# First modulation tables of a streaming encoder step: conditioning vectors as the stationary operand, rows of the weight as the stream

## The edit

The ring now takes, for the first sixteen units, half a block of rows: 128 rows of w_ada times 1024 columns, so that each partition receives one piece of 4 KB. The conditioning vectors, padded with zeros from 9 to 32 columns, are the stationary operand, and the weight rows stream past, 512 columns at a time. The four parts of 512 columns go to four strips of 32 partitions of one PSUM bank, each summed over the eight blocks of rows. Both tables are complete only after the last unit. VectorE then copies the 128x512 result, TensorE turns it in four transposes, and VectorE adds the bias into the two tables. The other four tables are made as before.

```diff
+    MOD_ROWS, MOD_PARTS = 32, 4
-        condT = sb("condT", [P, DC, N_COND])
+        condT = sb("condT", [P, DC, MOD_ROWS])
+        mod_rows = sb("mod_rows", [P, 512])
+            def load_ada_rows(a):
+                k, half = a // 2, a % 2
+                if a >= ADA:
+                    sp.wait_ge(s["ada_used"], a - ADA + 1)
+                sp.dma_start(ada[:, a % ADA].rearrange("p k c -> p (k c)"),
+                             IN["w_ada"][0, k * P:(k + 1) * P, half * D:(half + 1) * D]).then_inc(ada_loaded[a % ADA], 16)
...
             for a in range(2 * DC):
-                load_ada(a)
+                load_ada_rows(a)
...
+            def ada_first(a):
+                k, half = a // 2, a % 2
+                pe.wait_ge(ada_loaded[a % ADA], 16 * (a // ADA + 1))
+                columns = ada[:, a % ADA].rearrange("p k c -> p (k c)")
+                for q in range(2):
+                    part = half * 2 + q
+                    last = pe.matmul(ps_F[part * MOD_ROWS:(part + 1) * MOD_ROWS, 0, :], condT[:, k, :],
+                                     columns[:, q * 512:(q + 1) * 512], start=(k == 0), stop=(k == DC - 1))
+                last.then_inc(s["ada_used"], 1)
+
+            def turn_mod():
+                pe.wait_ge(s["mod_rows_ready"], 1)
+                for i in range(4):
+                    last = pe.transpose(ps_B[:, 4, i * P:(i + 1) * P], mod_rows[:, i * P:(i + 1) * P], K["ident"][:])
+                last.then_inc(s["mod_turned"], 1)
...
             for a in range(2 * DC):
-                ada_columns(a, 4 + a // DC)
+                ada_first(a)
                 if a == 12:
                     pe.wait_ge(s["taps_ready"], 1)
                     turn(0, 0)
                     turn(0, 1)
+            turn_mod()
             pe.wait_ge(s["modulated"], 1)
             turn(0, 2)
...
+            def keep_first(j):
+                dve.wait_ge(s["mod_turned"], 1)
+                by_half = lambda v: v.rearrange("p (h i) c -> p h i c", h=2)
+                turned = ps_B[:, 4, :].rearrange("p (i h c) -> p h i c", i=4, h=MOD_PARTS)[:, 2 * j:2 * j + 2, :, 0:N_COND]
+                bias = biasT[:, j * DC:(j + 1) * DC].rearrange("p (h i) -> p h i", h=2).unsqueeze(3)
+                dve.tensor_tensor(by_half(K["modT"][:, j]), turned, bias.to_broadcast([P, 2, 4, N_COND]), ALU.add
+                                  ).then_inc(s["mod_ready"], 1)
...
-            dve.tensor_copy(condT[:].rearrange("p k c -> p (k c)"), ps_B[:, 2, 0:DC * N_COND]).then_inc(s["cond_ready"], 1)
+            dve.memset(condT[:], 0.0)
+            dve.drain()
+            dve.tensor_copy(condT[:, :, 0:N_COND], ps_B[:, 2, 0:DC * N_COND].rearrange("p (k c) -> p k c", c=N_COND)
+                            ).then_inc(s["cond_ready"], 1)
...
-            keep_columns(0, 4, DC)
-            keep_columns(1, 5, 2 * DC)
+            dve.wait_ge(s["ada_used"], 2 * DC)
+            dve.tensor_copy(mod_rows[:], ps_F[:, 0, :]).then_inc(s["mod_rows_ready"], 1)
+            keep_first(0)
+            keep_first(1)
```

More of the change, by code:

```diff
@@ L200, in stage_front @@
         s = signals(nc, ctx, "front", "rows_loaded x_loaded cond_loaded bias_loaded gate_bias_loaded lnrow_loaded x0_stored "
-                             "silu_done taps_ps taps_ready cond_ps cond_ready ada_used mod_ready gate_added gate_ps "
+                             "silu_done taps_ps taps_ready cond_ps cond_ready ada_used mod_rows_ready mod_turned mod_ready gate_added gate_ps "
                              "gate_copied stats_done rstd_done x0_ready turned modulated h_high_ready hT_ready "
@@ L220, in _ @@
             w_ada = IN["w_ada"][0].rearrange("(k p) n -> p k n", p=P)
+            def load_ada_rows(a):
[4 more added lines that the diff above has]
+                             IN["w_ada"][0, k * P:(k + 1) * P, half * D:(half + 1) * D]).then_inc(ada_loaded[a % ADA], 16)
             def load_ada(a):
                 c0 = KINDS[a // DC] * D + a % DC * P
-                if a >= ADA:
-                    sp.wait_ge(s["ada_used"], a - ADA + 1)
+                sp.wait_ge(s["ada_used"], a - ADA + 1)
                 sp.dma_start(ada[:, a % ADA], w_ada[:, :, c0:c0 + P]).then_inc(ada_loaded[a % ADA], 16)
@@ L360, in ada_columns @@
                     last = pe.matmul(ps_B[:, bank, a % DC * N_COND:(a % DC + 1) * N_COND], ada[:, a % ADA, k, :],
-                                     condT[:, k, :], start=(k == 0), stop=(k == DC - 1))
+                                     condT[:, k, 0:N_COND], start=(k == 0), stop=(k == DC - 1))
                 last.then_inc(s["ada_used"], 1)
+            def ada_first(a):
[12 more added lines that the diff above has]
+                last.then_inc(s["mod_turned"], 1)
             def ada_rows(a, bank):
@@ L367, in ada_rows @@
                 for k in range(DC):
-                    last = pe.matmul(ps_B[0:N_COND, bank, q * P:(q + 1) * P], condT[:, k, :], ada[:, a % ADA, k, :],
+                    last = pe.matmul(ps_B[0:N_COND, bank, q * P:(q + 1) * P], condT[:, k, 0:N_COND], ada[:, a % ADA, k, :],
                                      start=(k == 0), stop=(k == DC - 1))
```

## The computation

```python
xp = layer_norm(x_prompt, ln_in_g, ln_in_b)             # (1, 2048, 1024); xs likewise (8, 16, 1024)
mod = (silu(c) @ w_ada + b_ada)[:, None, :]             # c: 1 prompt row + 8 sample rows, w_ada: 1024 x 6144
sh_m, sc_m, g_m, sh_f, sc_f, g_f = split(mod, 6, axis=-1)   # six tables of 1024 per conditioning row
h = x * (1 + sc_m) + sh_m                               # needs the first two tables
proj = h @ w_in                                         # 1024 x 2956
...                                                     # three mixers, w_out, LayerNorm, gated FFN, LayerNorm
```

## Where the time went without the edit

| | us |
|---|---|
| time, median of 3 runs (3574.36 to 3576.32) | 3576.2 |
| span of the profiled execution (its own time is not given beside it) | 3574.7 |
| TensorE matmul busy, whole span | 3344.8 (94%) |
| VectorE / ScalarE / GpSimd busy | 2050.0 / 1436.2 / 432.5 |
| TensorE busy from 0 to 86 us | 64.3 of 86 |
| TensorE busy from 86 to 520 us | 432.8 of 434 |
| ScalarE waits for the second table, until 70.7 us | 17.8 |
| TensorE waits from then for the first modulated tile split, until 84.0 us | 8.4 |
| VectorE copy of 128x512 out of PSUM (line 643), one | 0.68 |

### One profiled run, no edit

One profiled execution on the slowest core, in us unless ns is written; L12 is line 12 of the kernel. 1 busy time (PEld: TensorE's weight loads), 2 busy tenths in 40 slices (PEclk: granted clock), 3 DMA queues, 4 the chain that ended last, 5 costly groups with the idle time before them and its releaser, 6 DMA issues. The chain is left out here.

```text
span 3574.7 us, 64277 instructions
## 1 busy us (share of the span) xinstructions
PE 3344.8 (94%) x25969; PEld 2901.0 (81%) x25969; DVE 2050.0 (57%) x3391; ACT 1436.2 (40%) x2774; POOL 432.5 (12%) x664
## 2 busy tenths in 40 slices
PE   7999999976899996999698799999999999999997
PEld 7999989954788884666586798788888889988995
DVE  2655566755445444666488456554555456656755
ACT  1334443444344443666343334333433243344333
POOL 0000000021456552000132100000000000000000
PEclk9999999987899998999899899999999999999999
DMA  7577666742011115333466745343433433544533
GB/s 226 163 230 229 192 196 194 198 136 64 22 42 41 36 30 181 125 111 97 141 219 194 209 142 153 106 141 101 135 101 95 153 120 113 178 147 121 165 101 97
DMA packets 652291, 486.56 MB, mean 136 GB/s; under 512 B 63288, under 2 KB 598055, under 8 KB 651947
## 3 DMA queue, kind: packets, MB, share of 16 engines
q1 hardware_dynamic: 606216, 392.55, 37.5%
q0 software_dynamic: 24576, 70.12, 5.6%
q10 hardware_dynamic: 21216, 19.93, 1.8%
HBM read 397.51 MB, written 86.05 MB: 135 GB/s over the span
## 5 line engine op out<-in xcount | busy, mean ns | idle before, releaser
L1230 PE MATMUL ps_gate_up<-h2T_group_high,w_gate_up_high 128*128 128x384 f32 (+1 forms) x1760 | 627.6, 357 | 2.8 <-DVE w_gate_up_low L1327 2.3
L1231 PE MATMUL ps_gate_up<-h2T_group_low,w_gate_up_high 128*128 128x384 f32 (+1 forms) x1760 | 627.2, 356 | 0.0
L1232 PE MATMUL ps_gate_up<-h2T_group_high,w_gate_up_low 128*128 128x384 f32 (+1 forms) x1760 | 627.2, 356 | 0.0
L1230 PEld LDWEIGHTS ps_gate_up<-h2T_group_high,w_gate_up_high 128*128 128x128 f32 x1760 | 331.0, 188 | 30.6 <-issue 2.4
L1231 PEld LDWEIGHTS ps_gate_up<-h2T_group_low,w_gate_up_high 128*128 128x128 f32 x1760 | 331.0, 188 | 27.4
L1232 PEld LDWEIGHTS ps_gate_up<-h2T_group_high,w_gate_up_low 128*128 128x128 f32 x1760 | 330.9, 188 | 27.5
L1265 ACT ACTIVATE w_gate_up_high<-w_gate_up 128x1024 fp32r<-128x1024 f32 x220 | 233.0, 1059 | 178.2 <-PE ps_gate_up L1232 151.2
L1327 DVE TENSOR_TENSOR w_gate_up_low<-w_gate_up,w_gate_up_high 128x1024 fp32r<-128x1024 f32 x220 | 268.8, 1222 | 50.4 <-ACT w_gate_up_high L1265 50.2
L1333 DVE TENSOR_TENSOR w_down_low<-w_down_ring,w_down_high 128x512 fp32r<-128x512 f32 x220 | 152.1, 692 | 232.5 <-ACT w_down_high L1271 232.3
L433 PE MATMUL ps_feature<-hT_high,w_in_high 128*128 128x384 f32 (+1 forms) x816 | 272.7, 334 | 10.2 <-DVE hT_low L607 8.4
L435 PE MATMUL ps_feature<-hT_high,w_in_low 128*128 128x384 f32 (+1 forms) x816 | 267.6, 328 | 0.0
(11 more groups left out here) (446 smaller groups left out, 6792.0 us busy)
## 6 DMA issues: line engine op xcount, KB each, us to landing
w_gate_up<-in_w_gate SPq DMA_DIRECT2D x110, 512.0 KB, 3.7
w_gate_up<-in_w_up SPq DMA_DIRECT2D x110, 512.0 KB, 3.8
w_down_ring<-in_w_down SPq DMA_DIRECT2D x220, 256.0 KB, 2.8
w_in_ring<-in_w_in SPq DMA_DIRECT2D x84, 512.0 KB, 4.2
w_ada_ring<-in_w_ada SPq DMA_DIRECT2D x48, 512.0 KB, 5.1
s_ck_rows<-in_cache_c_k SPq DMA_DIRECT2D x32, 512.0 KB, 7.0
s_cv_rows<-in_cache_c_v SPq DMA_DIRECT2D x32, 512.0 KB, 5.2
d_convT<-scratch_convT SPq DMA_DIRECT2D x17, 576.0 KB, 4.3
```

The lines of the kernel that those rows point to most:

```text
L1230: pe.matmul(out, w_high, h_high, start=(k == 0), stop=False)
L1231: pe.matmul(out, w_high, h_low, start=False, stop=False)
L1232: last = pe.matmul(out, w_low, h_high, start=False, stop=(k == DC - 1))
```

## Expected

TensorE was taken to bound the opening: products about 29 us instead of 54.8, plus 2 to 3 for clock, turns 2 instead of 3.65, 0.3 fill, 2 tail; tables near 47 instead of 70.6, about 24 saved: 3552 us, between 3544 and 3566.

## On the chip

The kernel now needs 0.55% less time.

| | us |
|---|---|
| time before, median of 4 runs (3573.62 to 3576.32) | 3575.28 |
| time after, median of 4 runs (3551.81 to 3559.21) | 3554.69 |
| ratio, with its 95% interval | 0.9945 [0.9931, 0.9959] |
| span of the profiled execution after | 3557.6 |

What follows compares the result with a forecast made beforehand.

Steps and rivals of the forecast that it cites:

- Main cause: Opening, first two tables: TensorE sets the time; 256 weight-loading instructions become 64 long ones, 54.8 us down to about 29 us.
- The term for TensorE: Products of the first two tables: 64 instructions at 0.45 to 0.49 us, about 29 us, plus 2 to 3 us.
- side case: Opening: if neighbouring strips overlap, TensorE needs less and the transfers bound it, near 41 us; no separate chance given.
- The tail: Behind the last unit of the first two tables: copy, four turns and two adds, an estimated 2 us.
- its own terms: Opening: products about 29 us, slow start 2 to 3, two turns about 2, condT fill 0.3, tail 2.
- The front behind: Second add, modulation and first projection after the tables: moves up whole by about 24 us, because TensorE stays full.
- The other side: Opening: clock stays at half speed, 64 instructions take 55 us, tail adds 2, kernel 3578 us; slower 0.04.
- Large pieces: Loads of w_ada in 4 KB rows: transfers must keep up, 247 to 288 GB/s before; a few us waiting possible.

## Afterwards

### Why the prediction was right, and where its sum was not

The time was forecast at 3552 us and came out at 3554.7; the saving was forecast at about 24 us and was 20.6. The direction and its cause were right. Two of the numbers behind it were not: the time for the products, and the bytes that the transfers had to move.

- **Main cause, as forecast.** Before the change TensorE was the limit of the opening: 256 instructions, each with a 128x128 weight load for nine columns, took 54.8 us, with nothing between them but two turns of tokens. Streaming the weight rows past the conditioning vectors takes 64 instructions that occupy 19.6 us. With the new loads kept and only the old products put back, the kernel took 3577.8 us, a ratio of 1.0001 [0.9991, 1.0011] to the kernel before: the whole gain hangs on the products.
- **The term for TensorE was wrong in size.** The prediction had 64 instructions one after another, about 29 us, and 2 to 3 us more for a low clock at the start. They run up to four at a time, one in each strip of 32 partitions, and need 19.6. With a full-width stationary operand, where strips cannot run side by side, they occupied 32.0 us, which is the forecast.
- **That time was not worth what it seemed, because another limit took over.** The prediction named it as a side case: if strips overlap, the transfers bound the opening, near 41 us. They do bound it, with 14.1 us of TensorE's time spent waiting for loads, but the last unit began only at 47.3 us. With the strips taken away the two tables came just 1.4 us later; with the first store of x (1.5 MB) held back they came 6.4 us earlier, at 45.2, and about 4.8 of these are the store's.
- **The side case counted too few bytes.** The prediction had about 12 MB by 42 us, the store of x among them. The trace has 15.2 MB by 47.3 us, at 322 GB/s on average. Three loads of the projection's weights, 0.5 MB each, were issued at 28.0, 29.5 and 34.0 us, ahead of the last load of w_ada at 34.5; they are about half of the difference. What it brings to hold them back was not tried.
- **The tail was sized rightly.** An estimated 2 us behind the last unit was forecast for the copy, the four turns and the two adds. From the end of that unit (49.25 us) to the tables (51.57) it is 2.3. The last unit itself took 1.92 us, where single units between 17 and 37 us took 1.05 to 1.09: TensorE had stood still for 3.9 us before it, and the granted clock is 0.54 from 40 to 60 us, mostly the lower of its two levels (1.2 and 2.4 GHz).
- **In part right by luck.** The forecast had the tables ready near 47 us with TensorE as the limit; its own terms add up to about 48, a saving of 23 us. The tables were ready at 51.6 us with the transfers as the limit. About ten us less for the products than forecast were more than made up by 14.1 us of waiting for loads, which the forecast had put at a few us at most. The time came out so near because these two errors had opposite signs.
- **The front behind moved up.** The projection began 19.1 us earlier (84.01 to 64.90 us) in the profiled executions, the front ended 22.1 us earlier, and the medians moved by 20.6.
- **The other side did not come about.** It needed a clock that stays low throughout with instructions one after another. From 20 to 40 us the granted clock averaged 0.91; and even at the 1.92 us of a unit at the lower level, sixteen units would take about 31 us (an estimate), not 55.
- **Large pieces were no cause of the gain.** The prediction leaned on them to keep up. With pieces of 512 bytes instead of 4 KB the tables came 0.7 us later (52.2 us), though the rate fell from 396 to 359 GB/s between 7 and 28 us.

### What to carry to other kernels

When a product has one narrow side, make the narrow operand stationary and stream the wide one: the count of weight loads falls, and strips of 32 columns can run side by side. Before pricing such a change, add up all transfers that must land by the same moment, including stores and prefetches that merely happen then, since that sum can become the limit once TensorE is cheap, as it did here. A low rate of transfers under a busy engine need not be their limit: see first whether the engine gives its buffers back slowly.

### What was not expected of the hardware

- Four instructions of 512 columns in four strips of partitions began within 0.1 us of each other, and the four behind them 0.85 us later. A unit that had landed alone ran in two rounds of two, 1.05 us for its four instructions at the higher clock.
- A store and loads issued by another engine share the transfers: holding back a store of 1.5 MB moved the last load by 6.4 us. Of these 1.55 us were there when the store had only just been issued; the other 4.8 are close to the 4 that its bytes take at 370 to 400 GB/s.
- Pieces of 512 bytes moved 346 GB/s from 20 to 28 us, where pieces of 4 KB moved 418, with a DMA share above 1.0 in both. The Trainium skill's "DMA: Bandwidth & Descriptors", section Specifications, gives 512 bytes as the smallest transfer at line rate; the trace does not bear this out, since pieces of 512 bytes went 17% slower than those of 4 KB, and the measurement decides.
- The old products ran for 44.6 us without a gap at 0.214 us per instruction, where sixteen of the same form take 1.85 us (0.116 each) at 250 us: for all of this unbroken run TensorE stayed near half of its later pace. The granted clock reads 1.00 there, so in this opening the durations, not that column, tell the level.
